# Five 32 KB slots for the streamed expert weights, a written-out last pair, and a rearranged front

## The chip, the cores and the metric

One core of one Trainium2 chip runs the program. The metric is the device time of the program in microseconds (us), and the median of several runs counts. The profile shows one execution; its times run from the span's first instruction.

## The reference

One layer on 256 tokens of width 1024, in float32: a mixer with three branches, then a mixture of experts, then a norm.

```python
hn = rmsnorm(x, norm_mix[l])
proj = hn @ w_in[l]
u, p, bg, cg, hv = jnp.split(proj, splits, axis=-1)
y_ssm = s5_mixer(u, ...)            # state-space scan, gelu, gate
y_pool = pool_mixer(p, pool_w[l], pool_scale[l])
y_conv = short_conv_mixer(bg, cg, hv, conv_w[l])
...
x = x + mixed @ w_out[l]
x = x + moe_ffn(rmsnorm(x, norm_ffn[l]), router_w[l], router_b[l],
                w_gate_up[l], b_gate_up[l], w_down[l], b_down[l])
return rmsnorm(x, final_norm)
...
def expert_block(args):             # 32 experts, each token goes to 4 of them
    xb, e = args
    gu = xb @ w_gu[e] + b_gu[e]
    gate = jnp.minimum(gu[:, :D_EXPERT], SWIGLU_LIMIT)
    up = jnp.clip(gu[:, D_EXPERT:], -SWIGLU_LIMIT, SWIGLU_LIMIT)
    act = gate * jax.nn.sigmoid(SWIGLU_ALPHA * gate) * (up + 1.0)
    return act @ w_dn[e] + b_dn[e]
```

An expert has a gate-up matrix of 1024 by 2048 and a down matrix of 1024 by 1024; the 32 experts together are 402.65 MB, and each is read once.

## The kernel before

The work has two stages. The front computes the mixer and the routing. The experts then run in 16 pairs: for each pair VectorE builds a selection matrix (select), TensorE gathers up to 64 tokens for each of the two experts (gather, line 1334), adds the bias by a matmul against a one-hot (line 1380), runs gate_up for expert 0 and expert 1 (line 1347), turns the activations (turn_act, line 1358), runs down for both (line 1367), and scatters the result with the gate weights (line 1420); VectorE adds it to acc (line 1038). The next pair's gather stands between the two downs. The loop has two pairs in its body and eight turns.

SyncE's queue loads. First it issues the front's inputs and weights: x transposed (x_t) and the first 512 columns of w_in in three pieces each, constants, then w_in, w_out and w_glu in pieces of 1 MB. Then it issues the stream: 192 units of 2.097 MB (16 KB a partition), eight for the gate-up and four for the down of a pair. A unit goes into one of eight slots, six in the tile ring and two in the tile arena, which the front uses for other things before:

```python
sync.wait_ge(s.unit_used, N * 2 * PAIR_UNITS + n + 1)
...
sync.dma_start(slot(n), src.rearrange("e p f -> p (e f)")).then_inc(landed[n % RING], 16)
```

unit_used is counted up by TensorE: eight times in the front (after the first projection, after project(7), after the Toeplitz matmuls of line 1209, after the gate matmul of line 1262, after the last product with w_out, line 1117), and then once for each unit that its matmuls have read (gate_up after every second k, down after every four kf). arrived(N, n) is the wait for a unit's landing.

In the front, ScalarE scales x by the norm's weight (line 526), squares it (527) and then takes the sine (529) that the state-space parameters need; VectorE builds the parameters' powers from it; TensorE sums the squares over the features with a matrix of ones (line 1109), projects (lines 1099 and 1129), and applies the pooling matrix (line 1200) to pooled, which GpSimd computes in order of time (lines 475 to 485) and which the matmul reads through in_time, a strided view. GpSimd's own queue loads x_tok (line 499), the biases and the weight of the final norm, fnorm, already spread over the partitions.

After the last pair, each engine reads the flag that says whether a second round is needed. Then ScalarE squares and sums each half of the tokens (line 691, 1024 values at once), takes the root (693), VectorE takes the reciprocal (1069) and multiplies by it and by the norm's weight (1072), and SyncE stores four pieces.

Of the kernel before, what the change touches and what calls it, by code (L numbers as in the profile page):

```python
# [24 lines left out]
ALU = mybir.AluOpType  # L25
# [3 lines left out]
P = 128  # L29
TOK = 256  # L30
D = 1024
# [18 lines left out]
RING = 8  # L50
UNIT = 4096
HALF = 2048
FRONT_LOADS = 11
FRONT_UNITS = 8
PAIR_UNITS = 12
# [20 lines left out]
class Signals:  # L76

    def __init__(self, sem):
# [5 lines left out]
        self.ld_xt = [sem("ld_xt0"), sem("ld_xt1"), sem("ld_xt2")]  # L85
        self.ld_wu = [sem("ld_wu0"), sem("ld_wu1"), sem("ld_wu2")]
        self.ld_cst = sem("ld_cst")
        self.ld_col = sem("ld_col")
# [4 lines left out]
        self.ld_fn = sem("ld_fn")  # L93

        self.unit_used = sem("unit_used")

        self.sq_x = sem("sq_x")
        self.ss_x = sem("ss_x")
# [11 lines left out]
        self.hc_ready = sem("hc_ready")  # L110
# [96 lines left out]
        self.fin_ss = sem("fin_ss")  # L207
        self.sqrt_loaded = sem("sqrt_loaded")
        self.fin_sd = sem("fin_sd")
        self.fin_y = sem("fin_y")  # L210
# [6 lines left out]
        self.bias_zero = sem("bias_zero")  # L217
# [3 lines left out]
def build_program(nc, x_tok, x_t, consts, cols, ssm, w_in, w_glu, w_out, b_gu, w_gu, w_dn, b_dn, fnorm, out):  # L221
    ctx = ExitStack()
    with ctx:
# [5 lines left out]

        ring = sb("ring", 6 * UNIT)  # L230
        cst = sb("cst", C_END)
        col = sb("col", V_END)
        prm = sb("prm", S_END)
        acc = sb("acc", NT * D)
        xn = sb("xn", NT * D)
        bias = sb("bias", 2 * FE)
        bdn = sb("bdn", D)
        fn = sb("fn", D)
        arena = sb("arena", 15360)
        small = sb("small", 1060)  # L240
# [12 lines left out]

        ident = at(cst, C_ID, 128)
# [5 lines left out]
        rcnt = r3(at(cst, C_RC, 512), 2)  # L260

        xg = r3(at(arena, 0, 2048), NK)
        raw_pc = r3(at(arena, 0, 1024), 4)
        sq_cp = r4(at(arena, 1024, 1024), 2, 2)
        conv_y = r3(at(arena, 1024, 512), 2)
        gb = [at(arena, 2048 + 2048 * i, 2048) for i in range(2)]
        toep = at(arena, 2048, 4096).rearrange("p (j g h) -> p j g h", j=L8, g=G)
        hc = [at(arena, 6144 + 2048 * i, 2048) for i in range(2)]
        zt = at(arena, 6144, 1024)  # L270
        th2 = r3(at(arena, 7168, 1024), 4)
        raw_s = r3(at(arena, 8192, 1024), 4)
        sq_s = r3(at(arena, 9216, 1024), 4)
        gbt = at(arena, 10240, 4096).rearrange("p (g e r s) -> p g e r s", g=NP, e=2, r=2)
        vbuf = at(arena, 10240, 34 * 32)
        g1, g2, g3, zz = (at(arena, 10240 + 1024 * i, 1024) for i in range(4))
        spf = at(arena, 14336, NC * 32)
        sp = spf.rearrange("p (c r g) -> p c r g", c=NC, r=2)
        xht4 = at(arena, 0, 2048).rearrange("p (k i t) -> p i k t", k=NK, i=NT).rearrange(
            "p i (h k) t -> p i h k t", h=2)  # L280
        xht = r3(at(arena, 0, 2048), NK)
        rwn = r3(at(arena, 14336, 256), NK)
        lgt = at(arena, 12288, 256)
        rt = at(arena, 12544, 648)
        junk = at(arena, 6144, 2048)
# [8 lines left out]
        pooled, cgs, bgs = (r3(at(bias, 512 * i, 512), 2) for i in range(3))  # L294
        u_sb = at(bdn, 0, 1024).rearrange("p (g q c) -> p g q c", g=8, q=4)
        z_sb = at(fn, 0, 1024).rearrange("p (g j h) -> p g j h", g=8, j=L8)
        k_sb = r3(at(fn, 0, 512), 4)
        kt_sb = at(fn, 512, 512)
        conv_z = r3(at(fn, 0, 544), 2)

        n_small = [0]

        def sm(n):
            n_small[0] += n
            assert n_small[0] <= 1060
            return at(small, n_small[0] - n, n)

# [60 lines left out]
        def wts(n):  # L368

            return at(ring, HALF * (n if n < 9 else n + 1), HALF)  # L370
# [1155 lines left out]
```

## Time and profile before

| what | value |
|---|---|
| median of 3 runs | 1058.31 us (1058.29 to 1058.5) |
| the profiled execution, its own time | 1057.53 us |
| its span | 1055.6 us |
| TensorE busy, modelled | 979.9 us (93%), granted clock 0.998 |
| VectorE, ScalarE, GpSimd busy | 278.1, 118.8, 49.2 us |
| moved | 422.05 MB, mean 400 GB/s |

### The profile page before, as it was taken

How to read it: one execution, taken by the hardware profiler on the slowest of the kernel's cores; microseconds unless marked ns; L12 is line 12 of the kernel's file. 1: busy time of each engine (PE TensorE's matmuls, PEld its weight loads, DVE VectorE, ACT ScalarE, POOL GpSimd, SP SyncE). 2: the span in 40 equal slices, each digit the busy share in tenths (PEclk: the TensorE clock that was granted, in tenths of full speed). 3: DMA queues.
4: the chain of work that ended last, by engine and by line, in shares of the span. 5: the costliest groups of instructions: out<-in, count | busy, mean ns of one | idle time of the engine just before them, and what ended most of it. 6: DMA issues, size and time to landing. Idle time of an engine off the chain costs nothing.

```text
span 1055.6 us, 13454 instructions
## 1 busy us (share of the span) xinstructions
PE 979.9 (93%) x5504; PEld 404.9 (38%) x5504; DVE 278.1 (26%) x594; ACT 118.8 (11%) x205; POOL 49.2 (5%) x37
## 2 busy tenths in 40 slices
PE   8899999999999999898989899898989899998986
PEld 6776534333434332332424233332424232323323
DVE  6884413131312122112212122221122131221123
ACT  3334300000000000001000000000000000000012
POOL 1960000000000000000000000000000000000000
PEclk9999999999999999999999999999999999999999
DMA  9746699999999999999999999999999999999993
GB/s 347 285 163 262 268 378 427 430 427 428 427 428 428 429 428 431 427 428 427 428 428 429 428 431 427 428 427 428 428 429 428 430 428 428 427 428 428 430 427 156
DMA packets 34535, 422.05 MB, mean 400 GB/s; under 512 B 3920, under 2 KB 3920, under 8 KB 9808
## 3 DMA queue, kind: packets, MB, share of 16 engines
q1 hardware_dynamic: 32864, 417.88, 93.6%
q0 software_dynamic: 512, 2.36, 0.6%
q10 hardware_dynamic: 1136, 1.49, 0.5%
q8 instruction: 16, 0.26, 0.1%
q14 instruction: 7, 0.06, 0.0%
HBM read 419.48 MB, written 1.05 MB: 398 GB/s over the span
## 4 chain that ended last, share of the span: by engine, by line
PE 58%; DMA 36%; DVE 4%; ACT 1%; issue 1%; SPq 0%; DVEq 0%; ACTq 0%
DMA ring<-w_dn 36%; PE ps L1347 19%; PE ps L1367 18%; PE ps L1334 6%; PE ps L1420 6%; PE ps L1129 2%; PE ps L1117 2%; PE ps L1380 2%; DVE arena L1018 1%; DMA xn<-x_t 1%; PE ps L1262 1%; PE ps L1358 0%; PE ps L1403 0%; PE ps L1225 0%; PE ps L1154 0%
## 5 line engine op out<-in xcount | busy, mean ns | idle before, releaser
L1347 PE MATMUL ps<-ring,arena 128*64 128x512 f32 x1536 | 342.6, 596 | 20.8 <-DMA ring<-w_gu 20.8
L1347 PEld LDWEIGHTS ps<-ring,arena 128*64 128x64 f32 x1536 | 105.1, 137 | 235.6 <-issue 200.0
L1367 PE MATMUL ps<-ring,arena 128*64 128x512 f32 x768 | 175.4, 598 | 10.6 <-DMA ring<-w_dn 10.6
L1023 DVE TENSOR_SCALAR arena<-ps 128x512 f32<-128x512 f32 x32 | 22.1, 692 | 464.8 <-PE ps L1347 464.8
L1347 PE MATMUL ps<-arena 128*64 128x512 f32 x512 | 115.9, 594 | 14.9 <-DMA arena<-w_gu 14.9
L1367 PEld LDWEIGHTS ps<-ring,arena 128*64 128x64 f32 x768 | 52.1, 136 | 110.9 <-issue 92.2
L1018 DVE COPY arena<-ps 64x512 f32<-64x512 f32 x32 | 22.2, 694 | 193.1 <-PE ps L1367 193.1
L1420 PE MATMUL ps<-arena 128*128 128x512 f32 x128 | 59.1, 605 | 14.0 <-DVE arena L1018 14.0
L1347 PEld LDWEIGHTS ps<-arena 128*64 128x64 f32 x512 | 35.7, 137 | 91.7 <-issue 66.2
L1334 PEld LDWEIGHTS ps<-arena,xn 128*128 128x128 f32 x544 | 62.0, 192 | 13.4 <-issue 13.4
L1334 PE MATMUL ps<-arena,xn 128*128 128x128 f32 x544 | 65.2, 278 | 0.0
L1367 PE MATMUL ps<-arena 128*64 128x512 f32 x256 | 57.6, 592 | 0.0
L1038 DVE TENSOR_TENSOR acc<-ps,acc 128x512 f32<-128x512 f32 x64 | 44.3, 692 | 28.6 <-PE ps L1420 28.6
L669 ACT ACTIVATE arena<-ps 64x512 f32<-64x512 f32 x32 | 18.9, 590 | 219.2 <-PE ps L1367 219.2
L1420 PEld LDWEIGHTS ps<-arena 128*128 128x128 f32 x128 | 23.0, 189 | 51.0 <-issue 51.0
L657 ACT ACTIVATE arena<-ps 128x256 f32<-128x256 f32 x16 | 6.1, 383 | 310.8 <-PE ps L1391 310.8
L665 ACT ACTIVATE arena<-ps 128x512 f32<-128x512 f32 x32 | 19.1, 597 | 187.5 <-PE ps L1358 187.5
L661 ACT ACTIVATE arena<-arena 128x512 f32<-128x512 f32 x32 | 20.2, 630 | 140.0 <-DVE arena L1023 140.0
L1014 DVE TENSOR_TENSOR arena<-ps,col 128x512 f32<-128x512 f32 x34 | 23.5, 692 | 38.8 <-PE ps L1334 38.8
L1367 PEld LDWEIGHTS ps<-arena 128*64 128x64 f32 x256 | 18.4, 137 | 36.5 <-issue 36.5
L1117 PE MATMUL ps<-ring,arena 128*128 128x512 f32 x64 | 28.6, 597 | 0.2 <-ACT arena L597 0.2
L1129 PE MATMUL ps<-arena,ring 128*128 128x256 f32 x128 | 28.4, 380 | 0.0
(253 smaller groups left out, 520.7 us busy)
## 6 DMA issues: line engine op xcount, KB each, us to landing
ring<-w_gu SPq DMA_DIRECT2D x96, 2048.0 KB, 35.2
ring<-w_dn SPq DMA_DIRECT2D x48, 2048.0 KB, 30.0
arena<-w_gu SPq DMA_DIRECT2D x32, 2048.0 KB, 34.3
arena<-w_dn SPq DMA_DIRECT2D x16, 2048.0 KB, 34.4
ring<-w_in SPq DMA_DIRECT2D x5, 1024.0 KB, 17.5
ring<-w_out SPq DMA_DIRECT2D x4, 1024.0 KB, 18.3
ring<-w_in SPq DMA_DIRECT2D x2, 512.0 KB, 6.4
ring<-w_glu SPq DMA_DIRECT2D x1, 1024.0 KB, 18.4
```

Of the source, the lines that this page charges most:

```text
L661: A(tsb, gsb, ACT.Tanh, scale=ALPHA / 2).then_inc(s.th_ready, 1)
L1014: TT(xtg[:, 4 * b:4 * b + 4, :], r3(ps[:, b, :], 4), nf, ALU.mult).then_inc(s.xtg_ready, 1)
L1018: v.tensor_copy(ysb[64 * i:64 * i + 64, 512:1024], ps[64:P, Y_BANK[i], :]).then_inc(s.y_free, 1)
L1023: TS(gsb, ps[:, 2 + 2 * i, :], LIMIT, None, ALU.min).then_inc(s.g_ready, 1)
L1038: TT(o, ps[:, SC_BANK[n], :], o, ALU.add).then_inc(s.sc_added, 1)
L1117: return mm(ps[:, 2 + n, :], raw[:, k % 4, (n // 2) * P:(n // 2 + 1) * P], r3(wts(unit), 2)[:, k % 2, (n % 2) * 512:(n % 2) * 512 + 512], ...
L1129: last = mm(ps[:, 2 + f // 2, (f % 2) * TOK:(f % 2 + 1) * TOK], r3(wts(2 + k // 2), 2)[:, k % 2, f * P:(f + 1) * P], xg[:, k, :], start=(k ...
L1334: last = mm(ps[:, b, (k % 4) * P:(k % 4 + 1) * P], r3(xn[:, :], NT)[:, i, k * P:(k + 1) * P], sel[:, i].rearrange("p e c -> p (e c)"), sta ...
L1347: last = mm(ps[64 * h:64 * h + 64, 2 + 2 * e + b, :], xtg[:, k, 64 * e:64 * e + 64], r3(slot(n), 2)[:, k % 2, FE * b + 512 * h:FE * b + 51 ...
L1367: last = mm(ps[64 * h:64 * h + 64, Y_BANK[e], :], act_t[e][:, (kf % 4) * P + (kf // 4) * 64:(kf % 4) * P + (kf // 4) * 64 + 64], r3(slot(n ...
L1380: mm(ps[64 * h:64 * h + 64, 2 + g, :], onehot[32 * g:32 * g + 32, :], bias[32 * g:32 * g + 32, 512 * h:512 * h + 512], start=True, stop=False,
L1420: mm(ps[:, SC_BANK[n], :], scat_t[:, i * P:(i + 1) * P], ysb[:, 512 * h:512 * h + 512], start=True, stop=True).then_inc(s.sc_full, 1)
```

## The change

The stream has five slots of 32 KB a partition, all in the tile ring, and 96 units of 4.194 MB: four for the gate-up and two for the down of a pair. In the front the ring's slots hold all of the front's work tiles, and a count of its own, front_used, and other signals say when each slot is free; the Toeplitz matmuls give unit_used its first five counts at once. The loop has five pairs in its body and three turns, and the 16th pair is written out behind it. Its last unit arrives in four pieces (3, 3, 1 and 1 of eight kf), it gathers nothing for a next pair, and in that place two matmuls spread the final norm's weight, which now comes as a row beside the down bias, over the partitions. The small tiles move to the arena; the biases are packed denser.

In the front, SyncE's queue loads the first part of w_in in five pieces, ScalarE's queue x_t in four, and GpSimd's queue lambda. The squares of x are summed by four column tiles of 32 at once, and a copy and one matmul add the four parts. pooled is written in the matmul's order. The closing squares go by pieces of 512, GpSimd multiplies the first half of the tokens by the norm's weight, VectorE the second, and both ScalarE and VectorE scale.

```diff
-RING = 8
-UNIT = 4096
+RING = 5
+UNIT = 8192
...
-FRONT_UNITS = 8
-PAIR_UNITS = 12
+FRONT_UNITS = 5
+PAIR_UNITS = 6
+TURN = 5
+LOOPS = 3
+LAST = TURN * LOOPS
+ROUND_UNITS = 100
+PIECES = ((0, 3), (3, 6), (6, 7), (7, 8))
...
         def slot(n):
-            i = n % RING
-            return (at(ring, 0, UNIT), at(ring, UNIT, UNIT), at(ring, 2 * UNIT, UNIT), at(arena, 2048, UNIT),
-                    at(ring, 3 * UNIT, UNIT), at(ring, 4 * UNIT, UNIT), at(ring, 5 * UNIT, UNIT), at(arena, 8192, UNIT))[i]
+            return at(ring, (n % RING) * UNIT, UNIT)
...
             for m, (k0, k1) in enumerate(k_split):
-                sync.dma_start(at(xn, TOK * k0, TOK * (k1 - k0)), x_t[:, TOK * k0:TOK * k1]).then_inc(s.ld_xt[m], 16)
-                sync.dma_start(r3(at(ring, 512 * k0, 512 * (k1 - k0)), k1 - k0),
+                sync.dma_start(r3(at(w_u, 512 * k0, 512 * (k1 - k0)), k1 - k0),
                                w_in_k[:, k0:k1, 0:512]).then_inc(s.ld_wu[m], 16)
...
                 for u in range(PAIR_UNITS):
                     n = PAIR_UNITS * p + u
-                    sync.wait_ge(s.unit_used, N * 2 * PAIR_UNITS + n + 1)
-                    if u < 8:
-                        src = w_gu[bass.ds(t * 16 + (8 * p + u), 1), :, :]
+                    sync.wait_ge(s.unit_used, base_units(r, t) + n + 1)
+                    if p == 0:
+                        if u == 0:
+                            sync.wait_ge(s.front_used, 3)
+                        elif u == 1:
+                            sync.wait_ge(s.yt_full, 2)
+                        elif u == 2:
+                            sync.wait_ge(s.xo_full, 8)
+                        elif u == 3:
+                            sync.wait_ge(s.front_used, 6)
+                        elif u == 4:
+                            sync.wait_ge(s.front_used, 7)
+                    if u < 4:
+                        src = w_gu[bass.ds(t * (4 * TURN) + (4 * p + u), 1), :, :]
                     else:
-                        src = w_dn[bass.ds(t * 8 + (4 * p + u - 8), 1), :, :]
-                    sync.dma_start(slot(n), src.rearrange("e p f -> p (e f)")).then_inc(landed[n % RING], 16)
+                        src = w_dn[bass.ds(t * (2 * TURN) + (2 * p + u - 4), 1), :, :]
+                    src = src.rearrange("e p f -> p (e f)")
+                    if last and u == 5:
+                        for i, (k0, k1) in enumerate(PIECES):
+                            sync.dma_start(slot(n)[:, D * k0:D * k1], src[:, D * k0:D * k1]).then_inc(
+                                s.last_piece[i] if i < 3 else landed[n % RING], 16)
+                    else:
+                        sync.dma_start(slot(n), src).then_inc(landed[n % RING], 16)
...
+            nc.gpsimd.dma_start(at(prm, 0, S_BR), ssm[:, 0:S_BR]).then_inc(s.ld_lam, 16)
             pool.wait_ge(s.ld_cs, 16)
...
-            tt(pooled[:, :, :], pooled[:, :, :], pool_p[:, :, PADT:], ALU.subtract).then_inc(s.pooled_ready, 1)
+            tt(pooled_jc.rearrange("p k (j c) -> p k j c", j=L8), in_time(pooled), in_time(pool_p, PADT),
+               ALU.subtract).then_inc(s.pooled_ready, 1)
...
+            for h in range(2):
+                pool.wait_ge(s.sc_added, more * (4 * PAIRS * (ROUNDS - 1)) + (4 * PAIRS - 2 + h))
+                tt(at(xn, 512 * h, 512), at(acc, 512 * h, 512), (gsb, tsb)[h], ALU.mult).then_inc(s.fin_m0, 1)
...
+            act.dma_start(col, cols[:, 0:V_PW]).then_inc(s.ld_vec, 16)
+            for m, (k0, k1) in enumerate(x_split):
+                act.dma_start(at(xn, TOK * k0, TOK * (k1 - k0)), x_t[:, TOK * k0:TOK * k1]).then_inc(s.ld_xt[m], 16)
+                if m == 0:
+                    act.wait_ge(s.eps_ready, 1)
+                    A(ff_sd, epsc, ACT.Square)
+            act.dma_start(at(prm, S_BR, S_CR - S_BR), ssm[:, S_BR:S_CR]).then_inc(s.ld_ssm, 16)
...
                 for k in range(k0, k1):
                     A(xg[:, k, :], xt[:, k, :], ACT.Copy, scale=at(col, V_NM + k, 1)).then_inc(s.xg_ready, 1)
-                A(sqx[:, k0:k1, :], xt[:, k0:k1, :], ACT.Square).then_inc(s.sq_x, 1)
+                if m >= 2:
+                    k0 = k1 - 4
+                    A(sqx[:, k0:k1, :], xt[:, k0:k1, :], ACT.Square).then_inc(s.sq_x, 1)
             act.wait_ge(s.angle, 1)
             A(trig_sc, trig_sc, ACT.Sin).then_inc(s.trig, 1)
+            act.wait_ge(s.ss_part, 1)
+            A(ss_quarter, ps[:, 6, 0:TOK], ACT.Copy, scale=1.0 / 32).then_inc(s.ss_moved, 1)
             act.wait_ge(s.ss_x, 1)
...
+            A(ff_sd, epsc, ACT.Sqrt)
+            for n in range(4):
+
+                act.wait_ge(s.sc_added, more * (4 * PAIRS * (ROUNDS - 1)) + (4 * PAIRS - 2 + n))
+                A(sq_half(n), at(acc, 512 * n, 512), ACT.Square, accum_out=ff_ss[:, n:n + 1]).then_inc(s.fin_sq, 1)
+                if n % 2 == 1:
+                    i = n // 2
+                    act.wait_ge(s.fin_sq, n + 1)
+                    act.wait_ge(s.fin_b, i + 1)
+                    A(ff_sd[:, i:i + 1], ff_ss[:, n:n + 1], ACT.Sqrt, bias=ff_b[:, i:i + 1], scale=4.0 / D).then_inc(s.fin_sd, 1)
+            for i, h, sig in ((0, 0, s.fin_m0), (1, 1, s.fin_m1)):
...
+                A(o, o, ACT.Copy, scale=ff_r[:, i:i + 1]).then_inc(s.fin_act, 1)
...
+            fin_bias(0)
+            fin_bias(1)
             dve.wait_ge(s.sc_added, more * (4 * PAIRS * (ROUNDS - 1)) + (4 * PAIRS + 1))
...
+            fin_times(0)
+            fin_root(0)
+            fin_times(1)
+            fin_root(1)
...
+            for i, h in ((1, 0), (0, 1)):
+                o = at(xn, 1024 * i + 512 * h, 512)
+                TS(o, o, ff_r[:, i:i + 1], None, ALU.mult).then_inc(s.fin_dve, 1)
...
-                    for m in range(2 * k - 6, 2 * k - 2):
-                        last = mm(ps[:, 6, 0:TOK], ones, sqx[:, m, :], start=(m == 0), stop=(m == NK - 1),
-                                  skip_group_check=True)
...
+                    for m in range(4 * k - 12, 4 * k - 8):
+                        q = m % 4
+                        last = mm(ps[32 * q:32 * q + 32, 6, 0:TOK], ones[:, 0:32], sqx[:, m, :], start=(k == 3),
+                                  stop=(k == 4), skip_group_check=True)
...
+                if k == 5:
+                    pe.wait_ge(s.ss_moved, 1)
+                    mm(ps[:, 7, 0:TOK], ones, ss_quarter, start=True, stop=True).then_inc(s.ss_x, 1)
...
-                if k % 2 == 1:
+                if k % 4 == 3:
                     last.then_inc(s.unit_used, 1)
...
                 pe.wait_ge(s.t_free, 3 * T + 3)
-                for v in range(2):
-                    if v == 1:
+                arrived(r, t, PAIR_UNITS * p + 4)
+                for kf in range(NK):
+                    if kf == 4:
                         turn_act(T, 1)
-                    down(N, p, 0, v)
-                gather(T + r + 1)
+                    down(p, 0, kf)
+                if last_pair:
+                    for h in range(2):
+                        last = mm(ps[:, 4 + h, :], sel16[32 * h:32 * h + 32, :], bdn[32 * h:32 * h + 32, :],
+                                  start=True, stop=True)
+                    last.then_inc(s.fn_full, 1)
+                else:
+                    gather(r, t, p + 1)
...
+                for kf in range(NK):
+                    if last_pair and kf in (0, 3, 6):
+                        pe.wait_ge(s.last_piece[kf // 3], (r + 1) * 16)
+                    elif last_pair and kf == 7:
+                        arrived(r, t, PAIR_UNITS * p + 5)
+                    down(p, 1, kf)
```

fin_bias(i) waits for the square of the first half of a row and turns it into the bias of the root, fin_times(h) is the product with the norm's weight from PSUM, fin_root(i) the reciprocal.

## Rows read from the trace of the kernel before

**Rows 1.** The page, part 2: rate in 40 slices of 26.4 us.

```profile
GB/s 347 285 163 262 268 378 427 430 427 428 427 428 428 429 428 431 427 428 427 428 428 429 428 431 427 428 427 428 428 429 428 430 428 428 427 428 428 430 427 156
```

**Rows 2.** Stretches: us, busy by engine, granted clock, transfer share, GB/s.

```profile
16.00:24.00 8.00, 7.52 (x155) 6.25 (x145) 7.55 (x44) 0.40 (x1) 0.59 (x1) 1.00 1.03 408
32.00:34.00 2.00, 1.14 (x6) 0.66 (x4) 1.93 (x5) 1.43 (x6) 1.94 (x1) 1.00 1.03 390
44.00:72.00 28.00, 27.28 (x216) 22.79 (x211) 21.41 (x71) 9.15 (x13) 25.39 (x20) 1.00 0.20 59
126.00:134.00 8.00, 8.00 (x61) 4.19 (x61) 1.38 (x2) 0.00 (x0) 0.00 (x0) 1.00 0.06 25
200.00:1000.00 800.00, 745.51 (x3698) 274.61 (x3696) 164.52 (x277) 55.01 (x96) 0.00 (x0) 1.00 1.01 428
```

**Rows 3.** The chain of waits: bias matmuls (line 1380) of four pairs.

```profile
182.56 1.04 PE ps L1380 x16
...
236.61 1.04 PE ps L1380 x16
...
401.26 1.04 PE ps L1380 x16
...
460.01 1.04 PE ps L1380 x16
```

**Rows 4.** The chain of waits in the front.

```profile
2.65 8.23 DMA xn<-x_t
...
27.38 0.43 DVE arena L795
...
49.15 17.27 PE ps L1129 x80
66.42 1.84 PE ps L1200 x4
...
111.20 3.54 PE ps L1117 x8
...
129.56 13.88 PE ps L1347 x64
```

**Rows 5.** Timeline of VectorE near 15 us, of GpSimd near 60 us.

```profile
15.24 0.07 DVE L734 MEMSET small<- 128x16 f32 x1 [2.76 <-ACT small L529]
...
54.71 1.52 POOL L475 TENSOR_TENSOR xn<-xn,rb_x_sb 128x512 f32<-128x512 f32 x1
...
64.31 1.28 POOL L485 TENSOR_TENSOR bias<-bias,xn 128x512 f32<-128x512 f32 x1
...
69.10 1.46 POOL L499 DMA_DIRECT2D xn<-x_tok  x1 [0.31 <-POOL bias L494]
```

**Rows 6.** The chain of waits: transposes of a pair, then the last pair.

```profile
150.83 0.59 PE ps L1358 x4
...
1028.46 3.65 PE ps L1367 x16
1032.12 3.77 PE ps L1334 x32
1035.89 7.04 PE ps L1367 x32
...
1043.78 3.71 PE ps L1420 x8
```

**Rows 7.** Timeline: a scaling of 512, then the closing steps.

```profile
87.01 0.42 DVE L911 TENSOR_SCALAR arena<-arena 128x512 f32<-128x512 f32 x1
...
1047.51 0.69 DVE L1038 TENSOR_TENSOR acc<-ps,acc 128x512 f32<-128x512 f32 x1 [0.17 <-PE ps L1420]
...
1048.24 1.06 ACT L691 ACTIVATE arena<-acc 128x1024 f32<-128x1024 f32 x1 [0.24 <-DVE acc L1038]
...
1049.36 0.16 DVE L1069 RECIPROCAL small<-small 128x1 f32<-128x1 f32 x1 [1.16 <-issue]
...
1051.08 1.42 DVE L1072 SCALAR_TENSOR_TENSOR acc<-acc,small,fn 128x512 f32<-128x512 f32 x2
```

More of the change, by code:

```diff
@@ L216, in __init__, with build_program @@
         self.eps_ready = sem("eps_ready")
-        self.bias_zero = sem("bias_zero")
         self.bgh_ready = sem("bgh_ready")
-def build_program(nc, x_tok, x_t, consts, cols, ssm, w_in, w_glu, w_out, b_gu, w_gu, w_dn, b_dn, fnorm, out):
+def build_program(nc, x_tok, x_t, consts, cols, ssm, w_in, w_glu, w_out, b_gu, w_gu, w_dn, b_dn, out):
     ctx = ExitStack()
@@ L252, in r4 @@
             return ap.rearrange("p (a b c) -> p a b c", a=a, b=b)
+        bias, bdn = at(arena, 0, 512), at(arena, 512, 512)
+        onehot = r3(at(arena, 1024, 2 * SLOTS), 2)
+        routes_f = at(arena, 1152, 2 * NT * (NE + 2))
+        now = r4(at(arena, 1288, 8), 2, 2)
+        cst = at(arena, 1296, C_RC)
+        col = at(arena, 1792, V_PW)
+        keep = at(arena, 1864, 64)
+        prm = at(arena, 1928, S_END)
+        spf = at(arena, 4024, NC * 32)
+        rcnt = r3(at(arena, 5048, 512), 2)
+        col_w = at(arena, 5560, V_END - V_PW)
+        small = at(arena, 6072, 1008)
+        rb_x = at(arena, 7080, TOK)
         ident = at(cst, C_ID, 128)
@@ L271, in build_program @@
[L271 to L277, printed above, removed]
+        w_u = at(ring, 24576, 4096)
+        xg = r3(at(ring, 30720, 2048), NK)
+        raw_pc = r3(at(ring, 30720, 1024), 4)
@@ L419, in _ @@
-            with sync.Fori(0, PAIRS // 2) as t:
-                for p in range(2):
-                    stream(t, t, p)
+                    sync.wait_ge(s.unit_used, base_units(r, t) + n + 1)
[10 more added lines that the diff above has]
+                            sync.wait_ge(s.front_used, 7)
@@ L422, in _, with all_pairs @@
+            def all_pairs(r):
+                with sync.Fori(0, LOOPS) as t:
+                    for p in range(TURN):
+                        stream(r, t, p)
+                stream(r, LOOPS, 0, True)
+            all_pairs(0)
             sync.wait_ge(s.flag_ready, 1)
@@ L1047, in _ @@
             dve.wait_ge(s.flag_ready, 1)
-            gathered(0)
-            with dve.Fori(0, PAIRS // 2) as t:
-                for p in range(2):
-                    experts(t * 2 + p, t * 2 + p, 0)
+            gathered(0, 0, 0)
+            all_pairs(0)
             more = dve.value_load(flag[0:1, 0:1], min_val=0, max_val=1)
@@ L1429, in _ @@
                 with pe.Fori(1, ROUNDS) as r:
+                    for n in range(PAIRS * PAIR_UNITS, ROUND_UNITS):
+                        pe.wait_ge(landed[n % RING], r * (16 * ROUND_UNITS // RING))
+                        mm(ps[:, 3, 0:128], slot(n)[:, 0:128], slot(n)[:, 0:128], start=True,
+                           stop=True).then_inc(s.unit_used, 1)
                     pe.wait_ge(s.sc_added, r * (4 * PAIRS) + 1)
-                    gather(r * (PAIRS + 1))
-                    with pe.Fori(0, PAIRS // 2) as t:
-                        for p in range(2):
-                            experts(r * PAIRS + t * 2 + p, r, r * (PAIRS // 2) + t, p)
+                    gather(r, 0, 0)
+                    all_pairs(r)
 def kernel(x, norm_mix, w_in, ssm_lam_re, ssm_lam_im, ssm_b_re, ssm_b_im, ssm_c_re, ssm_c_im,
```

461 lines of the change are left out of this document (248 added, 213 removed).

## The prediction

> **What bounds the kernel now.** I read the page first, then the transfer rate over stretches of the run, then the chain of waits from its last piece backwards, and last the instructions of the front and of the tail in order of time. TensorE's busy time on the page is modelled, so the transfer rate is the steadier sign [rows 1]: from the seventh slice of 26.4 us to the last but one it lies between 427 and 431 GB/s. The chain says which of the two sets the pace [rows 3]. In the first pairs one pair's bias matmuls follow the other's after 236.61 - 182.56 = 54.05 us, which is TensorE's own work. Later they follow after 460.01 - 401.26 = 58.75 us, and 12 units of 2.097 MB in 58.75 us are 428.3 GB/s, the rate of the long stretch [rows 2]. So TensorE first lives on what was loaded ahead, catches up, and then waits about 4.7 us a pair for weights. The stream of weights (192 units, 402.65 MB) is the bound, and the end is: when the stream runs without gaps, plus its length, plus what follows its last data.
>
> The gaps lie in the front. Between 44 and 72 us the rate is 59 GB/s, between 126 and 134 us 25 [rows 2]: the loading queue waits for a slot. The first of these gaps costs nothing by itself: what counts is that all slots are full before TensorE frees the first one, and they are. The second gap is that state: eight slots (16.78 MB) full. It ends when the first unit, the first quarter of the 13.88 us of line 1347, is used: 129.56 + 3.47 = 133.03 us [rows 4].
>
> At the end, the wait for the second half of the last pair's first down matrix is over at 1028.46 us [rows 6]; this is unit 190 of 192, the 182nd after the eighth. 182 x 2.097 MB at 428.3 GB/s are 891.2 us; 133.03 + 891.2 = 1024.2, so the queue's start and the landing together take 4.2 us. From there to the span's end at 1055.57 TensorE and the closing steps are the path: 27.1 us.
>
> **The change, part by part.** *Ahead of the first pair.* Five slots of 4.194 MB hold 20.97 MB, one large unit more than before. They free at project(7) and the Toeplitz matmuls, at the state matmuls, at the eighth branch product, at the gate matmul and at the last product (111.20 + 3.54 = 114.7 us [rows 4]). Each is followed by 9.8 us of loading at most, so the fifth is in by about 127 us, ahead of need. The new queue idles longer there, and that costs nothing but the capacity. From the restart to the unit that begins the tail (the 95th of 96) there are 90 large units = 377.5 MB, against 381.7 MB before: 4.194 MB less, at 428.3 GB/s **-9.8 us**. But the first slot frees after four values of k, not two: 13.88/2 = 6.94 us after the first matmul instead of 3.47 [rows 4]: **+3.5 us**.
>
> *The rate.* A row of a transfer is 32 KB a partition instead of 16. The trace has three lengths: 390 GB/s at 32 to 34 us, where by its place in the queue w_glu goes (2 KB rows), 408 at 16 to 24 us (w_in, 4 KB), 428 with 16 KB [rows 2]. Per engine (a sixteenth) a 4 KB row takes 160.6 ns and a 16 KB row 612.6: a straight line through both has 36.8 ns a KB and 10.0 ns a row (and gives 383 GB/s at 2 KB, near the 390). A 32 KB row then takes 1215 ns: 431.5 GB/s, 9.720 us a unit instead of 9.793, over 90 units **-6.6 us**. Bounds: nothing, if the chip cuts such rows at 16 KB; and if the cost goes with the transfer and not with its rows, 1 MB in 2.570 us and 2 MB in 4.898 us give 242 ns a transfer and 439 GB/s, 90 x 9.554 us, -21.5 us. I take the line through the rows, since 390 at 2 KB in a 1 MB transfer speaks against the other.
>
> The Trainium skill (DMA: Bandwidth & Descriptors, Where 436 GB/s comes from) puts a ceiling of 435.2 GB/s on the 16 ports. By that the 439 could not be; a stream at the ceiling itself would take 867 us and the kernel about 1039. The trace's 428 lies below it.
>
> *Does TensorE keep up?* A pair still costs it 54.05 us, the stream 6 x 9.72 = 58.3. With 20.97 MB ahead, the second large unit is used 14 us after the first matmul; its slot can be asked for then, and the queue, started by the first unit's 6.94 us, is through with one unit 9.72 us later, at 16.7 us and the same delay in starting. 2.7 us is the closest; later slots come earlier still against the need. The loop with five pairs written out adds no instruction to a pair; its cover is the 4.3 us of waiting per pair.
>
> *The front.* The pooling matmul reads its operand in order: line 1200 has 4 passes in 1.84 us, 0.46 each, where the projections take 17.27/80 = 0.216 a pass [rows 4]: -0.97 us, right in the PE row that leads to the last projection. GpSimd's subtraction becomes strided, 1.28 to about 1.52 us as line 475 [rows 5]; it would end at 65.83, and TensorE comes at 66.42: hidden, with 0.6 us to spare. The column-tiled sums take their 2 us each to a quarter and add one matmul and a copy, but VectorE takes their result up at 27.38 us in the run of its own work, without a wait [rows 4]: nothing. The smaller first pieces: the last piece of x lands at 10.88 us [rows 4] and ScalarE's scaling, squares and sine follow it. Its bytes now compete with half the weights' instead of going behind 1 MB of them, but in 1 and 2 KB rows; I take 0.5 us, of bounds -1 to +1.5. The load of lambda moves to GpSimd's queue, and VectorE's sine argument hangs on it; there VectorE stands still for 2.76 us later on [rows 5], which covers a late landing up to that. Sum **-1.5 us**, bounds +1 to -2.5. x_tok comes from GpSimd's queue at 69.10 us [rows 5]; slot 0 is asked for only after the Toeplitz matmuls, behind project(7), so x_tok still has the engines for itself; b_gu and b_dn share them with the slots and are used only after the last product.
>
> *The tail.* The last pair's first down matrix now arrives as one unit: all of it, 3.6 + 0.6 + 3.6 us with the transposes between, comes after the landing instead of its second half (3.65), but the gather (3.77) is left out [rows 6]. Two matmuls for the final norm come in: a pass of 512 columns takes 3.71/8 = 0.46 us, two row groups at once, so 0.93 (1.86 if not at once). Then 7.04 as before; the small last pieces have all landed by then, so they win nothing. 15.7 us against 14.5. From there to the last addition 5.3 us as before. After it, now 7.4 us: VectorE comes out of the flag's branch 1.16 us after its last addition [rows 7]. The new closing goes through it earlier: ScalarE's first root needs fin_bias(0), which stands behind that branch, and ScalarE's third and fourth squares stand behind the root. So after the addition: 1.16 + 0.2 (bias) + 0.3 (root; a reciprocal of one column takes 0.16) + 0.75 (third square with the reading of its sum, by 1.06 for 1024 values) = 2.4; fin_bias(1) and fin_times(0), 0.2 + 0.7, reciprocal 0.2, fin_times(1) 0.7, reciprocal 0.2, two scalings of 0.42 (as line 911 [rows 7]) = 5.3 us, and 3.1 us from the last result to the end, as now. 8.4 against 7.4; GpSimd's products and the fn copies lie under the adds. Sum of the tail 29.4 against 27.1: **+2.3 us**; bounds 0 to +4.
>
> **Sum.** -9.8 + 3.5 - 6.6 - 1.5 + 2.3 = -12.1 us: a span of 1043.5. The same in one line: 133.03 - 1.5 + 3.47 = 135.0, + 4.2 + 874.8 = 1014.0, + 29.4 = 1043.4. The profiled execution took 1057.53, 1.9 outside its span, and the median of the runs is 0.8 above it: 1046 us.
>
> **Rivals.** (1) Rows of 32 KB go as two of 16: all else holds, 1052.6 us. For it: 16 KB is the longest row seen. Against it: up to there every length follows the line. (2) The cost goes with the transfer: 1031 us; against it the 390. (3) The other side: longer rows are served worse. The 16 engines then read from places twice as far apart, and w_gu's memory is asked in steps that no row shows. Each 1% of rate is 8.8 us; from 425.6 GB/s down (9.855 us a unit), 0.6% under the present rate, nothing is left. At 420 GB/s it is 1070 us. The long stretch's steady 428 and the rise with row length speak against it. The Trainium skill (DMA: Bandwidth & Descriptors, Latency and other measured facts) has a rule of this kind: a row pitch of a large power of two slows copies, 207 GB/s at 512 KiB and 164 at 2 MiB. Here the pitch goes from 16 to 32 KiB; no run so far shows a loss, and if the rate fell by that ratio, to 339, the kernel would take near 1285 us. (4) The first pair starts late, because lambda or x land late behind the new order: each us past VectorE's 2.76 us is one on the end; 3 us would make 1049, and only past 12 us would the gain be gone.
>
> **How the numbers follow.** No change is within 0.2%, 2.1 us, for this kernel. The forecast 0.70, with 1042 to 1050 from the bounds of front, tail and rate; (1) 0.17; (2) 0.04; (3) 0.05, of which 0.02 for the rule of pitch; (4) 0.04. The range goes from 1041.5 to 1054: nearly all of the forecast, (4), and most of (1). Faster: forecast, (1), (2), (4) but for a remainder, 0.92; same 0.02; slower 0.06.
>
> **What would show it.** Rate in the long stretch 431 to 432; pairs 58.3 us apart once TensorE waits; the first pair at 128.1 instead of 129.6 us; the restart of the stream near 137 us after an idle stretch of some 10; from the landing of the 95th unit to the end 29 us; ScalarE idle before its first closing root. Wrong would make it: a rate of 428 or less, a fifth slot not full by 133 us, or a wait of TensorE on x_tok or the pooled rows.

## The result, and the profile after

The changed kernel takes 1053.51 us (median of 5 runs, 1052.74 to 1053.96); the kernel before took 1058.31 in the runs beside it. The ratio is 0.9957, 95% interval 0.9946 to 0.9968: 4.8 us less, where 12.3 were forecast. The profiled execution took 1053.51 us, its span 1051.1 instead of the 1043.4 of the forecast. The 7.7 us between them are what has to be found. By the time alone this could be rival (1), whose price was 1052.6; the rate of the stream has to tell. The runs of the kernel before beside the experiments below have medians of 1057.67 to 1057.96, so times from different batches compare to about half a microsecond.

First the transfer rate of the long stretch (same columns as [rows 2]): 431 GB/s where it was 428, as forecast.

```profile
200.00:1000.00 800.00, 751.24 (x3710) 279.38 (x3708) 165.18 (x277) 55.01 (x96) 0.00 (x0) 0.99 1.00 431
```

Then the front, in timelines of ScalarE, VectorE, GpSimd and TensorE (start, length, engine and line, what it writes and reads; in brackets the idle time ahead of it and who ended it). Their counterparts of before are in [rows 4, 5].

```profile
11.87 1.71 ACT L588 ACTIVATE ring<-xn,arena 128x256 f32<-128x256 f32 x4 [0.33 <-DMA xn<-x_t]
...
15.83 0.23 ACT L593 ACTIVATE arena<-arena 128x32 f32<-128x32 f32 x1
...
16.21 0.07 DVE L816 MEMSET arena<- 128x16 f32 x1 [3.60 <-ACT arena L593]
...
65.41 2.15 POOL L538 TENSOR_TENSOR ring<-ring,xn 128x512 f32<-128x512 f32 x1
...
67.61 1.13 PE L1313 MATMUL ps<-ring,arena 128*128 128x256 f32 x4 [0.94 <-POOL ring L538]
...
128.67 1.11 PE L1492 MATMUL ps<-arena 32*64 32x512 f32 x16
129.72 1.51 PE L1460 MATMUL ps<-ring,arena 128*64 128x512 f32 x6
```

The last piece of x is scaled from 11.87 us on (it landed at 10.88 before), the sine ends about 1 us later, and VectorE, idle for 3.60 instead of 2.76 us, goes on at 16.21 instead of 15.24. GpSimd's strided subtraction takes 2.15 us, and TensorE waits 0.94 us for it. The first pair's gate-up begins at 129.72, against 129.56 in [rows 4]: the front gained nothing.

Next SyncE's issue that ends the idle stretch, of the kernel after and then of the kernel before.

```profile
136.99 0.33 SPq L465 DMA_DIRECT2D ring<-w_dn  x1
```

```profile
133.33 0.33 SPq L417 DMA_DIRECT2D ring<-w_dn  x1
```

The restart is 3.7 us later, as the larger unit's later release says, and the fifth slot was full by then. At the other end, TensorE's and the closing rows of the last pair (before: [rows 6, 7]):

```profile
1021.57 3.65 PE L1477 MATMUL ps<-ring,arena 128*64 128x512 f32 x16 [2.02 <-DMA ring<-w_dn]
...
1030.38 7.09 PE L1477 MATMUL ps<-ring,arena 128*64 128x512 f32 x32
...
1038.26 3.70 PE L1547 MATMUL ps<-arena 128*128 128x512 f32 x8 [0.80 <-DVE arena L1106]
...
1042.00 0.69 DVE L1127 TENSOR_TENSOR acc<-ps,acc 128x512 f32<-128x512 f32 x1 [0.17 <-PE ps L1547]
1043.53 0.15 DVE L1161 TENSOR_SCALAR arena<-arena 128x1 f32<-128x1 f32 x1 [0.84 <-issue]
...
1043.78 0.29 ACT L768 ACTIVATE arena<-arena 128x1 f32<-128x1 f32 x1 [2.05 <-DVE arena L1161]
```

From 1021.57 to the end of the span are 29.5 us; 29.4 were forecast. What misses is ahead of it: the 95th unit was to be there at 1014.0, and TensorE waits for it until 1021.57. Of these 7.6 us, 1.7 are the front's (129.72 instead of 128.06). The other 5.9 arise between the restart and this landing, although the stream moves at the forecast rate. Two more views show something there. The page's list of transfer queues (packets, MB, share) has, after and then before:

```profile
q8 instruction: 48, 0.79, 0.3%
```

```profile
q8 instruction: 16, 0.26, 0.1%
```

These are instructions that engines fetch from memory, 16 KB a packet. And the end of the stream, in stretches (columns as in [rows 2]), after and then before:

```profile
1020.00:1024.00 4.00, 2.43 (x12) 1.09 (x14) 1.35 (x2) 0.00 (x0) 0.00 (x0) 1.00 0.85 354
1024.00:1028.00 4.00, 4.00 (x22) 1.43 (x20) 0.00 (x0) 0.60 (x1) 0.00 (x0) 1.00 0.50 212
1028.00:1032.00 4.00, 4.00 (x20) 1.15 (x18) 0.69 (x1) 1.50 (x3) 0.00 (x0) 1.00 0.19 79
```

```profile
1034.00:1036.00 2.00, 2.00 (x19) 1.88 (x20) 0.77 (x2) 0.00 (x0) 0.00 (x0) 1.00 0.91 385
1036.00:1038.00 2.00, 2.00 (x10) 0.59 (x10) 0.62 (x1) 0.00 (x0) 0.00 (x0) 1.00 0.18 74
```

Before, all 16 transfer engines finish within some 2 us. After, the rate fades over some eight: from 1024 to 1028 us the transfer share is 0.50, so half of the engines are through while the other half still carry their rows. Last, TensorE's row at the end of a turn of the loop:

```profile
397.53 1.45 PE L1547 MATMUL ps<-arena 128*128 128x512 f32 x3
402.69 1.25 PE L1492 MATMUL ps<-arena 32*64 32x512 f32 x16 [3.71 <-issue]
```

It stands still for 3.7 us with nothing to wait for that the profile shows, here and once more at 695 us (7.5 us in all).

So there were three theories for the 5.9 us. **Fetching**: the body of five pairs is fetched anew in every turn, the packets hold up some transfer engines, and a unit has landed only when the slowest of them is through. **Rows**: 32 KB rows spread the engines by themselves. **Edges**: the stops at the turns' ends cost the time.

### The profile page after: what moved, and what is told of

Read it like the earlier page. It is cut to its first block and busy times, and to the rows that moved or that the text cites. A ratio compares the mean times of both kernels' runs of the same rounds, so it can differ in the third digit from the quotient of the medians.

```text
span 1051.1 us, 12960 instructions
## 1 busy us (share of the span) xinstructions
PE 976.3 (93%) x5478; PEld 403.5 (38%) x5478; DVE 276.9 (26%) x591; ACT 121.9 (12%) x213; POOL 51.3 (5%) x39
## 5 line engine op out<-in xcount | busy, mean ns | idle before, releaser
L1460 PE MATMUL ps<-ring,arena 128*64 128x512 f32 x2048 | 458.3, 603 | 23.0 <-DMA ring<-w_gu 23.0
L1460 PEld LDWEIGHTS ps<-ring,arena 128*64 128x64 f32 x2048 | 144.7, 139 | 314.1 <-issue 287.0
L1477 PE MATMUL ps<-ring,arena 128*64 128x512 f32 x1024 | 230.3, 597 | 10.4 <-DMA ring<-w_dn 10.3
L1477 PEld LDWEIGHTS ps<-ring,arena 128*64 128x64 f32 x1024 | 70.7, 137 | 146.6 <-issue 139.8
L1447 PEld LDWEIGHTS ps<-arena,xn 128*128 128x128 f32 x512 | 58.4, 192 | 12.6 <-issue 12.6
L1447 PE MATMUL ps<-arena,xn 128*128 128x128 f32 x512 | 61.4, 278 | 0.0
L1547 PEld LDWEIGHTS ps<-arena 128*128 128x128 f32 x128 | 23.0, 189 | 50.9 <-issue 49.2
L1098 DVE TENSOR_TENSOR arena<-ps,arena 128x512 f32<-128x512 f32 x32 | 22.1, 691 | 35.9 <-PE ps L1447 35.9
L1230 PE MATMUL ps<-ring 128*128 128x512 f32 x64 | 28.6, 596 | 0.0
L1242 PE MATMUL ps<-ring 128*128 128x256 f32 x128 | 28.4, 380 | 0.0
L1242 PEld LDWEIGHTS ps<-ring 128*128 128x128 f32 x128 | 24.1, 190 | 3.3 <-issue 0.2
L1492 PE MATMUL ps<-arena 32*64 32x512 f32 x256 | 18.0, 616 | 7.5 <-issue 7.5
L1471 PEld LDWEIGHTS ps<-arena 128*128 128x128 f32 x128 | 13.4, 140 | 26.0 <-issue 26.0
```

The lines of the kernel that those rows point to most:

```text
L1098: TT(xtg[:, 4 * b:4 * b + 4, :], r3(ps[:, b, :], 4), nf, ALU.mult).then_inc(s.xtg_ready, 1)
L1230: return mm(ps[:, 2 + n, :], raw[:, k % 4, (n // 2) * P:(n // 2 + 1) * P], r3(wts(unit), 2)[:, k % 2, (n % 2) * 512:(n % 2) * 512 + 512], ...
L1242: last = mm(ps[:, 2 + f // 2, (f % 2) * TOK:(f % 2 + 1) * TOK], r3(wts(2 + k // 2), 2)[:, k % 2, f * P:(f + 1) * P], xg[:, k, :], start=(k ...
L1447: last = mm(ps[:, b, (k % 4) * P:(k % 4 + 1) * P], r3(xn[:, :], NT)[:, i, k * P:(k + 1) * P], sel[:, i].rearrange("p e c -> p (e c)"), sta ...
L1460: last = mm(ps[64 * h:64 * h + 64, 2 + 2 * e + b, :], xtg[:, k, 64 * e:64 * e + 64], r3(slot(n), 4)[:, k % 4, FE * b + 512 * h:FE * b + 51 ...
L1477: last = mm(ps[64 * h:64 * h + 64, Y_BANK[e], :], act_t[e][:, (kf % 4) * P + (kf // 4) * 64:(kf % 4) * P + (kf // 4) * 64 + 64], r3(slot(n ...
```

## The experiments

**The body of the kernel before made longer.** Everything else is as before the change.

```diff
-            with pe.Fori(0, PAIRS // 2) as t:
-                for p in range(2):
+            with pe.Fori(0, PAIRS // TURN) as t:      # TURN = 4, on every engine
+                for p in range(TURN):
```

> The kernel before with one edit: the loop body has four pairs written out and four turns, instead of two and eight. Slots, rows, front and tail stay. Theory 1 (fetching): TensorE's instructions of a long body are read from memory again in every turn, in packets of 16 KB that each hold up one transfer engine by about 1 us; the engines that get more of them fall behind, and a unit has landed only when the last engine is through. Then the instruction packets go from 16 to 40 or more, the last units land 4 to 8 us later, and the time is 1062 to 1066 us. Theory 2 (rows): rows of 32 KB spread the engines, the loop is innocent: 1058 us, as before. Theory 3 (edges): TensorE's stops at the turns' ends are what costs: three edges of up to 3.7 us, so 1058 to 1069, with TensorE idle at three places and the landing later by the same amount.

Measured: 1066.15 us, ratio 1.0073 (1.0057 to 1.009), 8.3 us more. Its instruction queue and the end of its stream:

```profile
q8 instruction: 50, 0.82, 0.3%
```

```profile
1034.00:1036.00 2.00, 1.43 (x8) 0.64 (x10) 0.00 (x0) 0.60 (x1) 0.00 (x0) 1.00 1.01 418
1036.00:1038.00 2.00, 2.00 (x12) 0.71 (x10) 0.00 (x0) 0.00 (x0) 0.00 (x0) 1.00 0.61 262
...
1042.00:1044.00 2.00, 2.00 (x13) 0.96 (x13) 0.69 (x1) 0.00 (x0) 0.00 (x0) 1.00 0.37 156
```

With 16 KB rows, eight slots and the old front, a longer body alone brings the packets and the fading end. Rows are not needed for it. But not all of the 8.3 us is the stream's. TensorE's wait for the second half of the last pair's first down matrix, and VectorE's wait after its last addition:

```profile
1035.10 3.65 PE L1368 MATMUL ps<-ring,arena 128*64 128x512 f32 x16 [0.57 <-DMA ring<-w_dn]
...
1058.29 0.16 DVE L1070 RECIPROCAL small<-small 128x1 f32<-128x1 f32 x1 [3.45 <-issue]
```

The landing is 6.6 us later (1035.10 against 1028.46 in [rows 6]), of which 0.85 us come from a later restart (SyncE's issue at 134.18 instead of 133.33). Another 2.3 us arise behind the loop, where VectorE goes on after 3.45 us instead of 1.16 [rows 7].

**Four slots, so that two pairs suffice.**

```diff
-RING = 5
+RING = 4
-TURN = 5
-LOOPS = 3
+TURN = 2
+LOOPS = 7            # the 15th and 16th pair are written out
```

> The changed kernel with four slots of 32 KB in use instead of five, so that a body of two pairs is enough: seven turns of two pairs, then two pairs written out. One unit less is loaded ahead: +9.7 us. Theory 1: about 20 instruction packets instead of 48, the engines end close together, so 6 to 7.5 us of the landing come back: 1055.5 to 1057.5 us. Theory 2 (32 KB rows by themselves spread the engines): 1063 us. Theory 3 (edges): no stop of TensorE within the loop, 7.4 us back at most, 1056 to 1063; told from theory 1 by the instruction packets and by how the rate falls off at the stream's end.

Measured: 1057.28 us, ratio 0.9995 (0.9985 to 1.0005). One unit less loaded ahead cost only 3.8 of the expected 9.7 us against the changed kernel; 5.9 came back. The kernel with the late fifth unit (below, 1062.95) also loads four units ahead, with bodies of five pairs: against it, bodies of two pairs save 5.7 us. Its instruction queue:

```profile
q8 instruction: 20, 0.33, 0.1%
```

**One turn of 15 pairs.**

```diff
-TURN = 5
-LOOPS = 3
+TURN = 15
+LOOPS = 1
```

> The changed kernel with all 15 pairs of its loop written out in one turn: no jump back within the stream, the same slots and rows, and as many instructions to read from memory as before. Theory 1: as many instruction packets, the same uneven engines: 1053.5 us within 1.5. Theory 3 (the two jumps back, 3.7 us each of TensorE standing still and a lower clock after them, cost time): up to 7.4 us less, 1046 to 1050. Theory 2: 1053.5 us.

Measured: 1056.45 us, ratio 0.9984 (0.9974 to 0.9994): 2.9 us more than the changed kernel, which no theory had. TensorE has no stop between pairs any more, yet its landing comes at the same time, 0.17 us from the 1021.57. Most of what is added lies behind it, where VectorE leaves the loop and passes the second round's code:

```profile
1021.40 3.65 PE L1477 MATMUL ps<-ring,arena 128*64 128x512 f32 x16 [3.25 <-DMA ring<-w_dn]
...
1041.83 0.69 DVE L1127 TENSOR_TENSOR acc<-ps,acc 128x512 f32<-128x512 f32 x1 [0.17 <-PE ps L1547]
1045.65 0.15 DVE L1161 TENSOR_SCALAR arena<-arena 128x1 f32<-128x1 f32 x1 [3.13 <-issue]
```

3.13 us instead of 0.84. The edges inside the stream cost nothing: the waits for weights cover them. The length of the body alone doesn't set VectorE's wait: it was 0.84 with five pairs and 3.45 with four in the run above. Its cause stays open.

**Few matmuls.** This kernel leaves out three of four products of the gate-up and the down matrices; its time says nothing, its stream does.

```diff
+                if k % 4 != 3:        # in gate_up; the same for kf in down
+                    return
```

> The changed kernel with five slots, 32 KB rows and five pairs in the body, but TensorE multiplies only every fourth k of the gate-up and of the down matrices and leaves the rest of the products out (the output is then not the layer's); every wait, every release of a slot and every transfer stay. TensorE's body of five pairs is then about as long as one of two full pairs. The first slot is free about 5 us earlier and TensorE's work is shorter, so the total says nothing; what counts is the time from the queue's restart (its first issue after the idle stretch; 136.99 us in the changed kernel) to the start of the last pair's first down matrix (1021.57 there): 884.6 us. Theory 1 (fetching): 25 instruction packets or fewer instead of 48, the engines end close together, and that time is 876 to 879 us, 90 units at the long stretch's rate and a landing. Theory 2 (32 KB rows with five slots spread the engines by themselves): 884 to 885.

Measured: 17 packets, and from the restart (SyncE's issue) to the last pair's first down matrix 1010.73 - 132.36 = 878.4 us, where the changed kernel has 1021.57 - 136.99 = 884.6. The instruction queue, the two rows of the timeline, and the end of the stream:

```profile
q8 instruction: 17, 0.28, 0.1%
```

```profile
132.36 0.33 SPq L465 DMA_DIRECT2D ring<-w_dn  x1
...
1010.73 1.98 PE L1481 MATMUL ps<-ring,arena 128*64 128x512 f32 x4 [5.28 <-DMA ring<-w_dn]
```

```profile
1016.00:1020.00 4.00, 2.02 (x6) 0.33 (x4) 0.00 (x0) 1.55 (x3) 0.00 (x0) 0.72 0.70 283
1020.00:1024.00 4.00, 2.70 (x7) 0.82 (x6) 0.69 (x1) 1.02 (x2) 0.00 (x0) 0.50 0.00 0
```

Same slots, same rows, same number of pairs in the body, but a shorter body: the stream ends within some 3 us, and 6.2 us are gone. That is the missing 5.9.

This kernel also takes most of TensorE's work away, so by itself it doesn't exclude that TensorE held the stream up. The packets in the two traces settle it. From the restart to the end of the stream the changed kernel has 36 instruction packets, this one 5. In the changed kernel a packet takes 1.06 us, and a weight row that begins as the packet ends takes 1.72 us instead of 1.22: 1.56 us a packet in all. Of the 16 packets that end the stream, eight end between 1022.4 and 1025.0 us and eight between 1028.6 and 1030.8; here all 16 end between 1017.8 and 1020.1. The records don't name a packet's engine, but two groups of eight mean that half of the engines carry the packets, and 31 more of them at 1.56 us over eight engines are 6.0 us of the 6.2.

**Three slots, three pairs.** The same edit with RING = 3, TURN = 3, LOOPS = 5.

> The changed kernel with three slots of 32 KB in use and a body of three pairs (five turns, and the sixteenth pair written out as it is). Two units less are loaded ahead: two times 9.7, +19.4 us. It asks where between two pairs and four the fetching begins. TensorE issues 7418 instructions in 800 us of the changed kernel's long stretch, about 540 a pair: 1082 in a body of two, 1624 in three, 2165 in four. If three still fit, about 20 instruction packets, the engines end together, 6.2 us come back: 1066 to 1067.5 us. If not, 45 or more packets and 1072 to 1074 us. If three slots are too few to keep the queue filled, the rate of the long stretch falls below 430 GB/s and the time is above 1075.

Measured: 1067.43 us, ratio 1.009 (1.0073 to 1.0107), with 20 packets where two pairs had 20 and four had 50. Three pairs still fit, four don't.

**The terms of the sum.** First the unit loaded ahead:

```diff
                         elif u == 4:
-                            sync.wait_ge(s.front_used, 7)
+                            sync.wait_ge(s.unit_used, FRONT_UNITS + 1)
```

> The changed kernel, but the fifth unit is asked for only once TensorE has used the first, so that four units and not five are loaded ahead; slots, rows, loop and tail stay. If the amount loaded ahead counts in full, as the prediction's term of 9.8 us says, the stream stands still for 19 to 20 us instead of 9.7 and every later landing moves by one unit, 9.7 us: 1063 us. If a part of it is hidden (TensorE had a reserve that the trace does not show, or the uneven engines catch up in the pause), 1053.5 to 1060.

Measured: 1062.95 us, ratio 1.0046 (1.0029 to 1.0062): 9.4 us more. Then the rows:

```diff
-                        sync.dma_start(slot(n), src).then_inc(landed[n % RING], 16)
+                        for h in range(2):
+                            sync.dma_start(slot(n)[:, 4096 * h:4096 * h + 4096],
+                                           src[:, 4096 * h:4096 * h + 4096]).then_inc(landed[n % RING], 16)
```

> The changed kernel with each unit of 4.194 MB asked for by two transfers with rows of 16 KB, the rest as it is. The rate term of the prediction says 428.3 GB/s instead of 431.5, 90 units of 9.793 instead of 9.720 us: +6.6, 1060 us. If the row length gave nothing, 1053.5. Theory 2 (long rows spread the engines): the rate's loss is partly made up by an earlier landing, 1053 to 1056.

Measured: 1060.23 us, ratio 1.0018 (1.0009 to 1.0028): 6.7 us more. The long stretch is back at 428:

```profile
200.00:1000.00 800.00, 749.74 (x3684) 278.62 (x3680) 165.65 (x278) 55.06 (x96) 0.00 (x0) 0.98 1.01 428
```

**The front.** x on SyncE's queue again, but in its four pieces:

```diff
             for m, (k0, k1) in enumerate(k_split):
+                if m < 4:
+                    a, b = x_split[m]
+                    sync.dma_start(at(xn, TOK * a, TOK * (b - a)), x_t[:, TOK * a:TOK * b]).then_inc(s.ld_xt[m], 16)
```

> The changed kernel with the four pieces of x asked for by SyncE's queue, each ahead of its part of w_in, as before the change, instead of by ScalarE's queue. If the later landing of the last piece of x (11.9 instead of 10.9 us) is what took the front's gain, the sine and with it VectorE's row come 0.5 to 1 us earlier, the first pair begins at 127.7 to 128.2 us, and the time is 1052.5 to 1053.0. If TensorE or GpSimd set the front anyway, 1053.5.

Measured: 1051.51 us, ratio 0.9938 (0.9922 to 0.9955), 2.0 less than the changed kernel. That is more than the 0.5 to 1.0 expected, because x came earlier than before the change. ScalarE's scaling of the last piece and the first pair's bias matmuls, in the timeline, both moved by 1.7 us:

```profile
10.18 1.71 ACT L588 ACTIVATE ring<-xn,arena 128x256 f32<-128x256 f32 x4 [0.86 <-DMA xn<-x_t]
...
127.00 1.11 PE L1492 MATMUL ps<-arena 32*64 32x512 f32 x16
```

Then the pooled rows in order of time again:

```diff
-            tt(pooled_jc.rearrange("p k (j c) -> p k j c", j=L8), in_time(pooled), in_time(pool_p, PADT),
-               ALU.subtract).then_inc(s.pooled_ready, 1)
+            tt(pooled_jc[:, :, :], pooled[:, :, :], pool_p[:, :, PADT:], ALU.subtract).then_inc(s.pooled_ready, 1)
```

> The changed kernel with GpSimd's last subtraction of the pooling written in order of time, and TensorE reading it through the strided view, as before the change. GpSimd's step goes back from 2.15 to 1.28 us, TensorE's four passes from 1.13 to 2.00. If TensorE's wait of 0.94 us for that step is the price of the reordering, the two cancel: first pair within 0.2 us of 128.67, time 1053.5 within 0.5. If the wait comes from elsewhere, the passes' 0.87 us is lost: 1054.4. If TensorE's passes are hidden, 0.9 less: 1052.6.

Measured: 1052.95 us, ratio 0.995 (0.9933 to 0.9966). GpSimd's step and TensorE's passes go back to their times of before, and the wait is gone; 0.6 us to the changed kernel's median is about what two batches may differ by, so the reordering bought nothing. The profiled execution was the longest of the four (1054.78), with TensorE about 1.3 us later in the front than the changed kernel's, so the places of its rows do not compare. The two rows of the timeline:

```profile
65.25 1.28 POOL L538 TENSOR_TENSOR ring<-ring,xn 128x512 f32<-128x512 f32 x1
...
68.04 2.00 PE L1312 MATMUL ps<-ring,arena 128*128 128x256 f32 x4
```

Last the sine, ahead of the last piece of x:

```diff
+                if m == 2:
+                    act.wait_ge(s.angle, 1)
+                    A(trig_sc, trig_sc, ACT.Sin).then_inc(s.trig, 1)
```

> The changed kernel with ScalarE's sine moved ahead of the last piece of x (its argument is there at about 10.1 us, the sine stands at 15.83 behind the last piece's scaling and square). If the front's row is the sine, VectorE's powers, and from them the scaled projection (TensorE waits 2.13 us for it) and GpSimd's pooling (TensorE waits 0.94 us), then VectorE goes on about 3.4 us earlier, both waits go, and the first pair begins 2.5 to 3.1 us earlier, at 125.6 to 126.2 us: 1050.4 to 1051.0 us. If another row stands close behind (the projection's own matmuls, w_in's landings), 1051.5 to 1053. If later scaling of x holds TensorE up, 1053.5 or more.

Measured: 1050.24 us, ratio 0.9925 (0.9908 to 0.9941), 3.3 less than the changed kernel; the bias matmuls of the first pair begin at 125.57, and both of TensorE's waits that the expectation names are gone.

**The tail's landings.**

```diff
+                    elif last and u >= 2:
+                        for h, sig in ((0, s.ld_xt[u - 2]), (1, landed[n % RING])):
+                            sync.dma_start(slot(n)[:, 4096 * h:4096 * h + 4096],
+                                           src[:, 4096 * h:4096 * h + 4096]).then_inc(sig, 16)
```

> The changed kernel with the last pair's third, fourth and fifth unit asked for in two halves of 16 KB rows, so that TensorE can begin on the first half. The stream's end stays where it is. If the tail begins too late because a whole unit has landed only when the slowest transfer engine has brought its last row, TensorE's three waits of the last pair (0.42, 1.93 and 2.02 us) go and nothing takes their place: 1049.1 to 1049.7 us. If the pieces of the last unit are then what it waits for, half of that comes back: 1051.5. If the tail is set by something else than these landings, 1053.5.

Measured: 1050.31 us, ratio 0.9929 (0.9913 to 0.9946), 3.2 less; in TensorE's timeline a wait of 0.69 us for the second half is left of the three:

```profile
1016.80 3.65 PE L1489 MATMUL ps<-ring,arena 128*64 128x512 f32 x16
1021.14 0.66 PE L1483 MATMUL ps<-arena 128*128 128x128 f32 x4 [0.69 <-DMA ring<-w_dn]
```

**All that helped, together**, with the closing squares ahead of the roots:

```diff
-                if n % 2 == 1:
-                    i = n // 2
+            for i in range(NT):
+                n = 2 * i + 1
```

> The changed kernel with what the other runs pointed to: x asked for by SyncE's queue, the sine ahead of the last piece of x, the last pair's third to fifth unit in halves, and the four closing squares ahead of both roots. From 1053.5: 3.0 to 3.5 for the front, 3.2 for the halves, about 1.0 for the closing: 1045.5 to 1046.5 us. If front and tail hide each other in part (TensorE then comes earlier than the slowest engine's rows land), 1047 to 1049.

Measured: 1044.97 us, ratio 0.9877 (0.9861 to 0.9894). It is 8.5 us faster than the changed kernel and the fastest of all; the fetching is still in it, with 48 packets. What the order of the closing squares gave was not measured alone.

## Why the prediction was right in most of its terms and wrong in its sum

| step | forecast, us | measured, us | from |
|---|---|---|---|
| one unit more loaded ahead | -9.8 | -9.4 | the late fifth unit |
| first slot free later | +3.5 | +3.5 | restart 136.99 against 133.33, less the front's 0.16 |
| rate | -6.6 | -6.7 | the half rows |
| front | -1.5 | +0.2 | 129.72 against 129.56 |
| tail | +2.3 | +2.4 | 29.5 against 27.1 |
| longer body | 0 | +6.2 | few matmuls, 884.6 - 878.4 |

The measured terms add up to -3.8; the spans differ by 1051.1 - 1055.57 = -4.5.

**The step that failed** is in "Does TensorE keep up?": "The loop with five pairs written out adds no instruction to a pair; its cover is the 4.3 us of waiting per pair." TensorE does keep up, and the cover does hold its stops at the turns' ends. But the sentence looked for the price on TensorE, and it fell on the stream: the longer body's instructions come through the same transfer engines as the weights. The sum has no term for it; it measured +6.2 us. Spread evenly over the 16 engines, 31 packets at 1.56 us would be 3.0 us an engine; on half of them they are 6.0, and a unit waits for the slower half. That the length of the body makes the packets, and the packets' absence brings the time back, four kernels show: four pairs in the old kernel, four slots, few matmuls and three slots. Why the packets fall on half of the engines, and why the row behind a packet takes longer, stays open.

The Trainium skill (Runtime: NRT & Kernel Launch, Instruction fetch mechanics) states that TensorE holds 2048 instructions and refills in blocks of 16 KiB. The runs agree: 0.79 MB in 48 packets are 16 KB each, and at about 540 matmul passes and weight loads a pair (7418 in the 800 us, 58.3 us a pair) three pairs are about 1620 and fit, four are about 2160 and don't. The same section calls the cost of crossing a block mostly hidden, and says that kernels prefer full unrolling where possible. The measurement differs: here the blocks cost 6.2 us, because the transfer engines that bring them are the bound, and the loop written out once was 2.9 us slower.

**The front** was mis-sized in both of its terms. The last piece of x came 1.0 us later, not earlier; the bounds held that (+1.5), the value taken did not. The sine, VectorE's row and GpSimd's pooling all moved with it. The pooling matmul did shorten, by 0.87 us against the same step in time order (2.00 to 1.13). But GpSimd's step ended at 67.56 instead of 65.83 us: 1.10 us because it began later (65.41 against 64.31) and 0.63 because it took 2.15 and not 1.52. So the "0.6 us to spare" became a wait of 0.94. The row of line 475 was a poor stand-in for a step with both operands strided. With x on SyncE's queue the first pair is 1.7 us earlier, at the forecast place, but with a wait of 0.95 us for the pooled rows still in it: x made up for that, and the match is luck. VectorE's wait for its parameters was 4.1 us where it was 4.0, so lambda cost nothing. x_tok and b_gu kept nobody waiting, and b_dn only GpSimd (16.93 us, 13.20 before), off the path: TensorE reaches the first pair without a wait.

**The rivals.** Rows cut at 16 KB fell, since halving them by hand costs 6.7 us. The cost per transfer (439 GB/s) and the loss with longer rows or pitch fell with the 431. A late first pair was half true, by 0.2 us instead of 3. The time lies inside the range, and 0.9 us from rival (1)'s 1052.6, but by luck: its cause is one that neither the sum nor a rival had.

## What to carry to other kernels

Price the length of an unrolled body as a transfer: count the instructions of a turn on the busiest engine and look in the queue list whether their packets go on after the first turns; in a kernel bound by its transfers they delay the slowest engines, not the average. Look also behind the loop: two of the longer bodies added 2.3 us there. Ask of each landing how much of the unit its user needs first: the last units in halves gave back 3.2 us without moving the stream. Where a front is a row of small steps, find the step that the next engine idles for (here the sine) before shortening others.

## What the runs showed of the hardware

A row of 32 KB a partition raises the stream from 428 to 431 GB/s, on the straight line through the shorter rows: a packet of 32 KB took 1216 ns (median), where the line gave 1215. TensorE's jump back in a body of five pairs stops it for 3.71 us, and in the 3.5 us after one the granted clock was 0.65, so partly at the 1.2 GHz level. The stretch after the first jump, of the changed kernel:

```profile
402.50:406.00 3.50, 3.31 (x22) 1.01 (x24) 0.00 (x0) 0.00 (x0) 0.00 (x0) 0.65 1.02 440
```

The clock also fell without a jump. In the kernel with four slots TensorE waited 2.02 us for a unit of the last pair, and its 32 passes then took 8.78 us instead of the 7.09 of the same line 10 us earlier; the granted clock from 1016 to 1020 us was 0.57. A wait of that length did not always lower it: in the changed kernel TensorE waited 2.02 us ahead of 1021.57, and the granted clock stayed at 1.00 from 1020 to 1032 us. TensorE's row in the kernel with four slots:

```profile
1015.20 8.78 PE L1461 MATMUL ps<-ring,arena 128*64 128x512 f32 x32 [2.02 <-DMA ring<-w_gu]
```
